# The experts' down product by channel tile, and the gate's remainder ahead of the next gate

## What was changed

The down product takes the channel tile as its outer loop: for each k it runs both halves, so that both banks are open at once, and `dn_mm` is counted after each k instead of each half. The copy into `hdn` of tile k waits for the matmuls of that tile only. Both copies to `y` wait for the whole product. VectorE makes the low part of `gT` of block u-1 before the gate of block u instead of after it.

```diff
                 def down(i, u):
                     pe.wait_ge(s["gt_v"], i * UN + (u + 1))
-                    pe.wait_ge(s["ldn_v"], i * (2 * UN) + (2 * u + 2))
-                    for half in range(2):
-                        if later(i, u, 1):
-                            pe.wait_ge(s["y_a"], i * (2 * UN) + (2 * u - 1 + half))
-                        for k in range(2):
+                    for k in range(2):
+                        pe.wait_ge(s["ldn_v"], i * (2 * UN) + (2 * u + k + 1))
+                        for half in range(2):
+                            if k == 0 and later(i, u, 1):
+                                pe.wait_ge(s["y_a"], i * (2 * UN) + (2 * u - 1 + half))
                             cols = slice(k * D + half * 512, k * D + half * 512 + 512)
                             mm(bank[6 + half], gT[:, 0, k, :], hdn[:, cols], start=(k == 0), stop=False)
                             mm(bank[6 + half], gT[:, 0, k, :], ldn[:, u % UN, cols], start=False, stop=False)
...
                 def hdn_of(i, u, k):
                     if k == 0:
                         act.wait_ge(wdn_in[u % UN], i * 16 + 16 * (u // UN + 1))
-                        if later(i, u, 1):
-                            act.wait_ge(s["dn_mm"], i * (2 * UN) + 2 * u)
+                    if later(i, u, 1):
+                        act.wait_ge(s["dn_mm"], i * (2 * UN) + (2 * u + k - 1))
...
                 def yev(i, u, half):
                     b = u % 2
-                    act.wait_ge(s["dn_mm"], i * (2 * UN) + (2 * u + half + 1))
+                    act.wait_ge(s["dn_mm"], i * (2 * UN) + (2 * u + 2))
...
                         lup_of(i, u + 1, 0)
                         lup_of(i, u + 1, 1)
+                        gt(i, u - 1)
                         gate(i, u)
-                        gt(i, u - 1)
                         xt(i, u + 1)
```

## The computation

```python
def body(acc, inp):
    tok, wt, e = inp                       # one block: 128 tokens of one expert
    xb = h_pad[tok]
    yb = (jax.nn.silu(xb @ w1[e]) * (xb @ w3[e])) @ w2[e]    # w1, w3: 1024x256, w2: 256x1024
    return acc.at[tok].add((yb * wt[:, None].astype(yb.dtype)).astype(acc.dtype)), None
```

## Baseline

| | |
|---|---|
| median of 3 runs | 2832.98 us (2826.9 to 2835.61) |
| the profiled execution's own time | 2840.43 us |
| its span in the profile | 2838.6 us |
| PE busy | 2579.1 us (91%) |
| DVE busy | 1456.1 us (51%) |
| ACT busy | 1031.0 us (36%) |

### Its profile

One profiled execution on the slowest core, in us unless ns is written; L12 is line 12 of the kernel. 1 busy time (PEld: TensorE's weight loads), 2 busy tenths in 40 slices (PEclk: granted clock), 3 DMA queues, 4 the chain that ended last, 5 costly groups with the idle time before them and its releaser, 6 DMA issues. The chain is left out here.

```text
span 2838.6 us, 31091 instructions
## 1 busy us (share of the span) xinstructions
PE 2579.1 (91%) x10382; PEld 1683.7 (59%) x10382; DVE 1456.1 (51%) x2345; ACT 1031.0 (36%) x1651; POOL 265.4 (9%) x352
## 2 busy tenths in 40 slices
PE   6798999999679999999969999996899999999968
PEld 4456754458445675444845444354577777777757
DVE  4564212453366431145342227324788888888843
ACT  3201123322220112332230204101387887877740
POOL 0000000220000000022000000000122222222210
PEclk9799999999789999999979997996999999999989
DMA  3330112102234001210221110012699999999945
GB/s 139 115 145 30 38 45 74 60 11 79 74 114 154 32 32 51 69 65 8 82 106 52 67 37 1 0 37 82 239 350 354 354 341 346 353 349 348 363 166 194
DMA packets 83093, 394.23 MB, mean 139 GB/s; under 512 B 18480, under 2 KB 18608, under 8 KB 64688
## 3 DMA queue, kind: packets, MB, share of 16 engines
q1 hardware_dynamic: 63120, 359.29, 34.2%
q0 software_dynamic: 19872, 33.60, 3.1%
HBM read 391.77 MB, written 39.85 MB: 152 GB/s over the span
## 5 line engine op out<-in xcount | busy, mean ns | idle before, releaser
L397 PE MATMUL bank<-hT,ring 128*128 128x512 f32 x1216 | 550.4, 609 | 7.1 <-DMA ring<-in_stream 5.0
L397 PEld LDWEIGHTS bank<-hT,ring 128*128 128x128 f32 x1216 | 234.4, 197 | 288.2 <-issue 285.9
L2438 DVE TENSOR_TENSOR weights_low<-expert_weights,weights_high 128x1024 fp32r<-128x1024 f32 x272 | 320.5, 1219 | 17.8 <-ACT weights_high L2177 17.8
L2177 ACT ACTIVATE weights_high<-expert_weights 128x1024 fp32r<-128x1024 f32 x272 | 273.8, 1060 | 25.0 <-DMA expert_weights<-in_expert_up 19.9
L2085 PE MATMUL ps<-weights_high,xb_parts 128*128 128x512 f32 x544 | 216.6, 398 | 3.1 <-DVE xb_parts L2455 3.1
L2087 PE MATMUL ps<-weights_high,xb_parts 128*128 128x512 f32 x544 | 216.2, 397 | 0.0
L2086 PE MATMUL ps<-weights_low,xb_parts 128*128 128x512 f32 x544 | 216.1, 397 | 0.0
L2444 DVE TENSOR_TENSOR weights_low<-expert_weights,weights_high 128x1024 fp32r<-128x1024 f32 x136 | 166.4, 1225 | 77.4 <-ACT weights_high L2185 77.4
L2185 ACT ACTIVATE weights_high<-expert_weights 128x1024 fp32r<-128x1024 f32 x136 | 143.3, 1056 | 138.5 <-PE ps L2110 138.5
L2108 PE MATMUL ps<-weights_high,gT 128*128 128x512 f32 x272 | 115.3, 424 | 42.2 <-DVE gT L2449 42.2
L1448 PE MATMUL ps<-hT,ring 128*128 128x512 f32 (+1 forms) x352 | 133.1, 535 | 0.0
(11 more groups left out here) (471 smaller groups left out, 4389.3 us busy)
## 6 DMA issues: line engine op xcount, KB each, us to landing
expert_weights<-in_expert_up SPq DMA_DIRECT2D x68, 2048.0 KB, 11.2
ring<-in_stream SPq DMA_DIRECT2D x160, 512.0 KB, 3.5
expert_weights<-in_expert_down SPq DMA_DIRECT2D x68, 1024.0 KB, 6.5
lat<-in_ada SPq DMA_DIRECT2D x48, 512.0 KB, 3.8
expert_weights<-expert_rows SPq DMA_DIRECT2D x8, 2048.0 KB, 19.5
expert_weights<-in_stream SPq DMA_DIRECT2D x6, 512.0 KB, 7.2
arena<-in_const SPq DMA_DIRECT2D x1, 2432.0 KB, 14.8
xT<-in_x SPq DMA_DIRECT2D x2, 1024.0 KB, 6.1
```

What stands on the lines that cost most here:

```text
L397: last = mm(b[:], w[:, k * P:(k + 1) * P], hT[:, k, :], start=(k == 0), stop=(k == KD - 1))
L2177: af(hup[:, cols], wup[:, u % UN, cols], ACT.Copy).then_inc(s["hup_a"], 1)
L2438: v.tensor_tensor(lup[:, u % UN, cols], wup[:, u % UN, cols], hup[:, cols], ALU.subtract).then_inc(s["lup_v"], 1)
```

## Timing with the edit

The kernel needs nearly the same time, 0.43% less.

| | before | after |
|---|---|---|
| median of 7 runs each | 2832.71 us (2826.9 to 2839.7) | 2822.3 us (2816.91 to 2823.69) |
| ratio | | 0.9957, 95% interval 0.9942 to 0.9972 |
| span of the profiled execution | 2838.6 us | 2816.5 us |

The kernel became 0.43% faster; the interval allows 0.28% to 0.58%, or 8 to 16 us. The two profiled executions differ by 22 us, more than the medians do, so the time is read from the runs and the trace only for where it came from. From the first down matmul of the expert stage to the last it is 693.7 us before and 676.2 us after, 17.5 us less; the other 4.6 us between the two executions lie outside of that stage, where the diff changes nothing.

A forecast was written before the change was run, and what follows sets the result against it. The prediction took TensorE, waiting for gT's remainder, to bound the expert loop. Terms of 0.11 us and at most 0.08 us made about 0.18 us a block, 12 us over some 67 blocks: 2821 us, range 2810 to 2831.

The forecast's parts named there:

- the nearly full engine: Expert loop: TensorE is nearly full; nearly all its idle time is waiting for gT's remainder from VectorE, 0.56 us a block.
- The order's term: VectorE: gT's remainder, put ahead of the gate, starts some 0.15 us after gT's first part, 0.11 us sooner.
- The channel order's term: ScalarE: down copies start after six of twelve matmuls, so its queue no longer holds silu; at most 0.08 us shows.
- ScalarE's queue: ScalarE's copies ahead of silu: with the channel order they run about 0.9 us earlier and leave the path.
- The wait of TensorE that would be left: TensorE's wait for gT's remainder falls by about 0.18 us to some 0.38 us a block; silu and gT's parts stay in series.
- the later gate and token remainders: VectorE: the gate and the xb remainders come 0.2 to 0.3 us later, with over a microsecond to spare.
- The way to slower: Denser TensorE drops to a mean clock of 0.95: some 32 us lost against 12 gained, 2853 us; slower by over 0.3%: 0.06.
- the milder miss: DMA engines, busy 0.94 of one stretch of the expert loop, let the loop shorten by only half of the forecast gain.

## Looking back

### Why the prediction was right in its time and wrong in its terms

The main cause of the measured 0.43% is VectorE's order: made ahead of the next gate, the remainder of gT (its low part) lets the down product start 0.25 us sooner in each block, and with that order alone the kernel took 0.9944 of the time before (0.9924 to 0.9963). Over some 67 blocks 0.25 us is 17 us, just above what the interval of the whole change allows (8 to 16 us); why its times show less was not found. The channel order gave nothing: alone it took 0.9993 (0.9981 to 1.0005). The prediction had 2821 us from 0.11 us for the order and 0.08 us for the channel order. The time came to 2822.3 us, but neither term was right: one was too small, the other came out as none, and that the sum fell within 2 us of the time is in part luck.

- That TensorE is the nearly full engine and that its wait for gT's remainder is the time to be had: right. It waited 31.3 us in 56 blocks before and 18.4 us in 57 after, 0.56 and 0.32 us a block.
- The order's term, 0.11 us, was too small: 0.25 us was measured. The prediction let the remainder start 0.15 us behind gT's first part, a hand-over (the end of one instruction to the start of the one that waits for it) for which it gave no row; another pair, silu and the gate, has about that, 0.14 us in one block. From ScalarE's part to VectorE's remainder it is 0.03 us (0.79 to 0.82 us behind the up product in the mean, with the order alone).
- The channel order's term, at most 0.08 us, was right up to its last step and came out as none. ScalarE's wait ahead of the down copies fell from 114.0 to 22.3 us, silu started 0.08 us sooner, and the remainder ended 0.09 us sooner. That the rest of the chain would then follow is the step that failed: the channel order also split TensorE's wait for the low weights into one for each channel tile, and the hand-over from the remainder to the first down matmul grew from 0.16 to 0.24 us. With one wait for both tiles again the channel order alone took 0.9979 (0.9967 to 0.9991), and the whole change 0.9918 (0.9905 to 0.9930) instead of 0.9957 (0.9942 to 0.9972). The prediction put the split wait at nothing, without a reason.
- ScalarE's queue was to run 0.9 us earlier. Measured from the up product's end, its up copies end 0.56 us earlier; then a wait that did not hold it before holds it, as the third of them must let TensorE read the part that it overwrites (13.2 us in 57 waits).
- The wait of TensorE that would be left, forecast as 0.38 us a block, was 0.32 us. Silu, gT's first part and the remainder do stand in series behind the up product: together they end 1.17 us behind it, while TensorE's own transposes end at 1.09 us (median).
- That the later gate and token remainders would hold nothing was right, although the gate started 0.41 us later behind the up product in the mean, and not 0.2 to 0.3: the up product's wait for the token remainders is 3.1 us in the whole profile, before and after.
- The way to slower, a lower granted clock for a denser TensorE, did not come: it stayed at 1.00 from 2600 to 2680 us. Nor did the DMA engines let only half of the gain through, the milder miss: their share went from 0.94 to 0.96 and the waits of the loop show no copy that waited for weights to arrive.

What stays open is the finer mechanism of the longer hand-over. It goes with the number of waits that stand behind the wait for gT on TensorE: where one stands there, the mean of a step of the loop is 0.13 to 0.14 us, where two stand, 0.22 to 0.25 us; and one step in the loop's four, which has two in every kernel, shows 0.22 to 0.23 us in all. The second wait is in each case an instruction more ahead of the matmul. Whether its wait costs the time, or any further instruction there would, was not separated, and placing the wait for gT last was not tried. The Trainium skill says in "Perfetto Trace Analysis", section "Identifying Dependency Chains", to look in the instruction's text for the semaphores that it waits on, as an instruction that waits for several engines may have further wait instructions put ahead of it. The compiled program of the changed kernel agrees: an EVENT_SEMAPHORE, an instruction that only waits, holds a wait for the copies to `y` ahead of the matmul, behind the wait for gT, and the hand-over there went from 0.16 to 0.24 us.

### What to carry to other kernels

On a chain that crosses engines, price each hand-over by the same pair of engines and instructions, not by a neighbour, and count the waits that a diff adds between the last arrival and the instruction that it releases. Wait once for what has long arrived: a finer wait for data that was already there bought nothing and cost 0.08 us a block here. A chain of waits that moves to another engine is no gain by itself: the channel order alone moved it from ScalarE to TensorE, and the time stayed within 0.2%.

### What the runs showed of the hardware

- Hand-overs between the same two engines differ: ScalarE's gT to VectorE's remainder took 0.03 us, ScalarE's silu to the gate 0.16 us (means of a loop). The gate takes its scale from a column that the loop's counter chooses; the cause was not tested.
- A further wait ahead of a matmul, in an instruction of its own behind the last arrival, was not free although what it waited for had long arrived: 0.08 us in the mean (0.24 against 0.16 us), shown by taking it back in two kernels.
